# The first item's phase of a routed expert block, in another order on the engines

**Profiler page.** The page is one execution under the profiler, slowest core; times in us unless marked ns, Lnnn a source line. Parts: engine busy times, 40 slices in busy tenths (PEclk is TensorE's granted clock), DMA queues, the critical chain, the costliest instruction groups (busy, mean ns, idle before and its releaser), DMA issues.

```text
span 1449.3 us, 20109 instructions
## 1 busy us (share of the span) xinstructions
PE 1384.0 (95%) x6496; PEld 1123.2 (78%) x6496; DVE 1249.4 (86%) x1085; ACT 1001.6 (69%) x1004; POOL 264.8 (18%) x285
## 2 busy tenths in 40 slices
PE   7998769889999999999999999999999999999995
PEld 5787447767888888888888888888888888888884
DVE  6898866779999999999999989989998999998894
ACT  5246483556777777777777777777777777777773
POOL 3000000054211112211211111222212111212111
PEclk9999879999999999999999999999999999999998
DMA  8412106589999999999999999999999999999971
GB/s 248 172 39 88 30 1 247 192 248 306 411 395 389 380 369 367 380 383 362 378 371 360 374 363 372 377 371 376 363 374 374 372 361 368 378 363 375 368 263 22
DMA packets 96986, 446.79 MB, mean 308 GB/s; under 512 B 14912, under 2 KB 19024, under 8 KB 63936
## 3 DMA queue, kind: packets, MB, share of 16 engines
q1 hardware_dynamic: 82960, 422.86, 77.0%
q0 software_dynamic: 12000, 20.49, 5.6%
q10 hardware_dynamic: 2000, 3.10, 0.7%
HBM read 439.70 MB, written 22.43 MB: 319 GB/s over the span
## 4 chain that ended last, share of the span: by engine, by line
PE 89%; DVE 3%; ACT 2%; issue 2%; POOL 2%; DMA 1%; ACTq 0%; POOLq 0%; DVEq 0%
PE psum L1422 27%; PE psum L1424 27%; PE psum L1423 27%; PE psum L1774 2%; PE psum L1783 2%; POOL slot_table L526 1%; PE psum L1800 1%; DMA xg<-hn_rows,slot_i 1%; DVE acc L995 1%; PE psum L1522 1%; DVE prob L1074 0%; PE psum L1546 0%; PE psum L1430 0%; ACT uT_hi L625 0%; PE psum L1589 0%
## 5 line engine op out<-in xcount | busy, mean ns | idle before, releaser
L1271 DVE TENSOR_TENSOR wlo<-ring,whi 128x2048 fp32r<-128x2048 f32 x384 | 871.6, 2290 | 102.1 <-ACT whi L820 98.2
L820 ACT ACTIVATE whi<-ring 128x2048 fp32r<-128x2048 f32 x384 | 737.6, 1921 | 198.4 <-PE psum L1424 198.3
L1422 PE MATMUL psum<-whi,xT_hi 128*128 128x512 f32 x1024 | 403.4, 394 | 9.4 <-DVE xT_lo L1277 5.9
L1423 PE MATMUL psum<-whi,xT_lo 128*128 128x512 f32 x1024 | 399.8, 390 | 0.0
L1424 PE MATMUL psum<-wlo,xT_hi 128*128 128x512 f32 x1024 | 399.7, 390 | 0.0
L1422 PEld LDWEIGHTS psum<-whi,xT_hi 128*128 128x128 f32 x1024 | 192.7, 188 | 49.8 <-DVE xT_lo L1277 6.3
L1424 PEld LDWEIGHTS psum<-wlo,xT_hi 128*128 128x128 f32 x1024 | 192.8, 188 | 40.2
L1423 PEld LDWEIGHTS psum<-whi,xT_lo 128*128 128x128 f32 x1024 | 192.9, 188 | 38.7
L1422 PE MATMUL psum<-whi,aT_hi 128*128 128x512 f32 x512 | 203.0, 396 | 1.9 <-ACT y_sb L873 1.9
L1423 PE MATMUL psum<-whi,aT_lo 128*128 128x512 f32 x512 | 200.4, 391 | 0.0
L1424 PE MATMUL psum<-wlo,aT_hi 128*128 128x512 f32 x512 | 200.3, 391 | 0.0
(11 more groups left out here) (261 smaller groups left out, 1310.2 us busy)
## 6 DMA issues: line engine op xcount, KB each, us to landing
ring<-in_w_gate_up SPq DMA_DIRECT2D x256, 1024.0 KB, 7.9
ring<-in_w_down SPq DMA_DIRECT2D x128, 1024.0 KB, 7.1
ring<-in_w_in SPq DMA_DIRECT2D x9, 1024.0 KB, 13.4
ring<-in_w_out SPq DMA_DIRECT2D x4, 1024.0 KB, 5.0
h<-in_x SPq DMA_DIRECT2D x4, 512.0 KB, 5.3
hn_rows<-hn ACTq DMA_DIRECT2D x4, 512.0 KB, 2.8
out<-h POOLq DMA_DIRECT2D x4, 512.0 KB, 10.8
bias_rows<-rows_st SPq DMA_DIRECT2D x1, 1280.0 KB, 4.8
```

Source lines behind the costliest of these rows:

```text
L820: nc.scalar.activation(whi[:, hi_of(number), :], ring[:, slot(number), :], ACT.Copy).then_inc(hi_ready, 1)
L1271: TT(wlo[:, slot(number), :], ring[:, slot(number), :], whi[:, hi_of(number), :].bitcast(F32), ALU.subtract).then_inc(lo_ready, 1)
L1422: MM(o, s_hi, m_hi, start=first, stop=False)
L1423: MM(o, s_lo, m_hi, start=False, stop=False)
```

**Timings so far.**

| | before |
|---|---|
| median of three executions | 1450.36 us |
| profiled execution, its own time | 1450.94 us |
| its span in the trace | 1449.3 us |
| TensorE busy (matmul) | 1384.0 us, 95% |
| VectorE busy | 1249.4 us, 86% |
| ScalarE busy | 1001.6 us, 69% |
| GpSimd busy | 264.8 us, 18% |
| chain that ended last | PE 89%, DVE 3%, ACT 2%, issue 2%, POOL 2%, DMA 1% |

**Reference program.**

```python
logits = (xt @ router_w) + router_b
top_vals, top_idx = lax.top_k(logits, TOP_K)          # TOP_K = 4
gates = jax.nn.softmax(top_vals, axis=-1)
...                                                   # tokens sorted by expert, blocks of 128 (an item)
def expert_block(args):
    xblk, e = args
    gu = xblk @ w_gate_up[e] + b_gate_up[e]           # 1024 x 2048 weights
    gate = jnp.minimum(gu[:, 0::2], SWIGLU_LIMIT)
    lin = jnp.clip(gu[:, 1::2], -SWIGLU_LIMIT, SWIGLU_LIMIT)
    act = gate * jax.nn.sigmoid(SWIGLU_ALPHA * gate) * (lin + 1.0)
    return act @ w_down[e] + b_down[e]                # 1024 x 1024 weights
```

**Modification.** No product and no sum is changed; instructions stand in another order, and eight small ones on another engine.

- The high parts of chunks 1 and 2 are made earlier in ScalarE's order; the exponentials of the gates are then together, and two of the stores of normalised rows come a little later.
- The eight `sel0` operations go from VectorE to GpSimd, each pair as soon as its rows are chosen.
- On VectorE `split_xgT(0)` comes ahead of chunk 1's low part, `place()` comes behind chunk 2's, and each low part of chunks 3 to 8 one piece of small work earlier.
- ScalarE asks for a `Silu` on a spare value before the phase's end.
- TensorE turns the second item's rows after chunk 6 in place of the gates, which are turned after chunk 7; the two halves of the rows' split are told apart (`xgT_half`, `split_half`), and chunk 8 waits for the first half only, chunk 12 for the second.

```diff
--- before.py
+++ after.py
@@ -531,6 +531,12 @@
             pool.wait_ge(logits_done, T)
             pool.wait_ge(bhl_ready, 2)
             pool.dma_start(b_hl[:, :], b_split[:, :]).then_inc(bhl_moved, 16)
+            for t in range(T):
+                pool.wait_ge(rows_chosen, t + 1)
+                for e in range(1, AHEAD):
+                    nc.gpsimd.tensor_scalar(out=sel0[:, t, e - 1, :], in0=place_no[:, e, :], scalar1=pos[:, t, e:e + 1],
+                                            scalar2=mask[:, t, 0, e:e + 1], op0=ALU.is_equal, op1=ALU.mult).then_inc(sel0_ready, 1)
+            pool.wait_ge(xgT_done, 2)
             pool.wait_ge(sel0_ready, T * (AHEAD - 1))
             nc.gpsimd.memset(xg[:, :], 0.0).then_inc(xg_cleared, 1)
             pool.wait_ge(slot0_ready, 1)
@@ -830,26 +836,29 @@
             logits_out(1)
             root(2)
             turned(2)
-            store(2)
+            hi_item(0, 1)
             logits_out(2)
             root(3)
             turned(3)
+            store(2)
             logits_out(3)
+            hi_item(0, 2)
             store(3)
             act.wait_ge(chunk_used, N_FRONT)
             for part in range(3):
                 act.dma_start(b_dn[part * E:(part + 1) * E, :], b_down).then_inc(b_dn_loaded, 16)
             gates_exp(0)
             gates_exp(1)
-            hi_item(0, 1)
             gates_exp(2)
-            hi_item(0, 2)
             gates_exp(3)
+
+            def xgT_half(n, half):
+                act.wait_ge(xgT_done, 2 * n + half + 1)
+                nc.scalar.activation(xT_hi[:, half * 4:half * 4 + 4, :], bank(6 + half), ACT.Copy).then_inc(xgT_hi, 1)
 
             def xgT_out(n):
                 for half in range(2):
-                    act.wait_ge(xgT_done, 2 * n + half + 1)
-                    nc.scalar.activation(xT_hi[:, half * 4:half * 4 + 4, :], bank(6 + half), ACT.Copy).then_inc(xgT_hi, 1)
+                    xgT_half(n, half)
 
             def sigmoid(n):
                 act.wait_ge(up_done, n + 1)
@@ -897,13 +906,16 @@
             nc.scalar.activation(b_dhl[:, :], b_dn[:, :], ACT.Copy).then_inc(bdn_hi, 1)
             hi_item(0, UP - 1)
             hi_item(0, UP + 0)
+            hi_item(0, UP + 1)
+            nc.scalar.activation(spare, eps, ACT.Silu)
             act.wait_ge(gdT_done, 1)
             act.wait_ge(hn_stored, 16 * T)
             nc.scalar.activation(gate_hl[:, :, :], bank(4)[0:3 * E, :].rearrange("p (t c) -> p t c", t=T),
                                  ACT.Copy).then_inc(gate_hi, 1)
-            hi_item(0, UP + 1)
+            act.wait_ge(chunk_used, chunk(0, UP - 1) + 1)
+            xgT_half(1, 0)
             sigmoid(0)
-            xgT_out(1)
+            xgT_half(1, 1)
             body(0, first=True)
             act.wait_ge(items_ready, 1)
             last = act.value_load(last_item_i[0:1, 0:1], min_val=E - 1, max_val=ITEMS - 1)
@@ -1225,12 +1237,6 @@
                 TS(sel_rows[:, t, :], place_no[:, 0, :], pos[:, t, 0:1], mask[:, t, 0, 0:1], ALU.is_equal,
                    ALU.mult).then_inc(rows_chosen, 1)
 
-            def next_lists():
-                for t in range(T):
-                    for e in range(1, AHEAD):
-                        TS(sel0[:, t, e - 1, :], place_no[:, e, :], pos[:, t, e:e + 1], mask[:, t, 0, e:e + 1], ALU.is_equal,
-                           ALU.mult).then_inc(sel0_ready, 1)
-
             def place():
 
                 link(TT(prod[:, :, :, :], onehj[:, :, :, :], pos[:, :, :].unsqueeze(2).to_broadcast([P, T, TOPK, E]), ALU.mult))
@@ -1271,11 +1277,14 @@
                 TT(wlo[:, slot(number), :], ring[:, slot(number), :], whi[:, hi_of(number), :].bitcast(F32),
                    ALU.subtract).then_inc(lo_ready, 1)
 
+            def split_half(n, half):
+                dve.wait_ge(xgT_hi, 2 * n + half + 1)
+                TT(xT_lo[:, half * 4:half * 4 + 4, :], bank(6 + half).rearrange("p (k c) -> p k c", k=4),
+                   xT_hi[:, half * 4:half * 4 + 4, :].bitcast(F32), ALU.subtract).then_inc(xgT_ready, 1)
+
             def split_xgT(n):
                 for half in range(2):
-                    dve.wait_ge(xgT_hi, 2 * n + half + 1)
-                    TT(xT_lo[:, half * 4:half * 4 + 4, :], bank(6 + half).rearrange("p (k c) -> p k c", k=4),
-                       xT_hi[:, half * 4:half * 4 + 4, :].bitcast(F32), ALU.subtract).then_inc(xgT_ready, 1)
+                    split_half(n, half)
 
             nc.vector.tensor_reduce(out=fold[:, :], in_=ident[:, :].rearrange("p (j e) -> p e j", j=GROUPS), axis=AX.X, op=ALU.add)
             COPY(tri_r[:, :], tri[:, :])
@@ -1297,10 +1306,11 @@
             position(2)
             choose(3)
             position(3)
+            split_xgT(0)
             lo_item(0, 1)
-            split_xgT(0)
-            next_lists()
             lo_item(0, 2)
+            place()
+            lo_item(0, 3)
             dve.wait_ge(slot0_done, 1)
             TS(slot0_i[:, 1:AHEAD], bank(4)[:, 497:496 + AHEAD], float(NOWHERE), None, ALU.add).then_inc(slot0_ready, 1)
 
@@ -1386,22 +1396,22 @@
                 split_xgT(b + 2)
                 lo_item(b, 2 * UP + 3)
 
-            lo_item(0, 3)
+            lo_item(0, 4)
             flags()
-            lo_item(0, 4)
-            place()
+            lo_item(0, 5)
             places()
-            lo_item(0, 5)
+            lo_item(0, 6)
             items()
+            lo_item(0, 7)
             dense_gates()
-            lo_item(0, 6)
             pick(0, sel_up, sel_up_ready, None)
+            lo_item(0, UP + 0)
             down_bias_low()
-            lo_item(0, 7)
-            lo_item(0, UP + 0)
+            split_half(1, 0)
+            dve.wait_ge(bdn_ready, 1)
+            clip(0)
+            split_half(1, 1)
             gate_low()
-            clip(0)
-            split_xgT(1)
             lo_item(0, UP + 1)
             body(0, first=True)
             last = dve.value_load(last_item_i[0:1, 0:1], min_val=E - 1, max_val=ITEMS - 1)
@@ -1827,6 +1837,8 @@
                 for k in range(UP):
                     if k == 0:
                         pe.wait_ge(lin_ready, b + 1)
+                    if first and k == 4:
+                        pe.wait_ge(xgT_ready, 4)
                     if k == 6:
                         transpose_act(b)
                     use_up(b, UP + k, k)
@@ -1855,12 +1867,12 @@
                 if k == 4:
                     item_table()
                 if k == 6:
-                    turn_gates()
+                    transpose_xg(1)
+            pe.wait_ge(items_ready, 1)
+            turn_gates()
             pe.wait_ge(bhl_moved, 16)
             bias_up(0)
-            pe.wait_ge(items_ready, 1)
-            transpose_xg(1)
-            pe.wait_ge(xgT_ready, 4)
+            pe.wait_ge(xgT_ready, 3)
             body(0, first=True)
             last = pe.value_load(last_item_i[0:1, 0:1], min_val=E - 1, max_val=ITEMS - 1)
             with pe.Fori(1, last) as b:
```

**Forecast.** TensorE was taken as the bound, GpSimd as the other limit. Terms 2.1 + 3.2 + 3.1 - 1.7 gave 6.7 us; with the gather's wait mostly gone, 7.5 us was taken, predicting 1442.9 us, range 1439.5 to 1448.0.

**After the run.** About level: a run takes 0.42% less time than it did.

Timed side by side, the changed kernel took 1444.02 us (median, 1440.64 to 1446.37), the kernel before 1448.86 us (1446.66 to 1450.49): a ratio of 0.9958, 95% interval 0.9948 to 0.9969. By the ratio and its interval that is 4.5 to 7.5 us less, about 6.1 us; the two medians lie 4.8 us apart.

The account below looks back on a forecast made before the run.

Parts of the forecast that it names:

- What TensorE gains there reaches the end undiminished: First item's phase: TensorE, 89% of the chain and full from 360 us on, passes what it gains earlier to the end.
- The start, 2.1 us: Ahead of chunk 0: the first rows' high parts, copied at 285.44, could start near 283.3, and TensorE 2.1 us earlier.
- The low parts of chunks 5 to 7, 3.2 us: With place() in VectorE's gap and lists on GpSimd, these come in time: about 3.2 of 3.4 us of waits saved.
- The passage to chunk 8, 3.1 us: Turning the second item's rows inside the phase, with the 1.28 us table load drawn ahead, takes off about 3.1 us.
- the wait of 2.3 us that I had shrinking: Second item's other wait, 2.3 us: shrinks but doesn't vanish, because sigmoid and clip still follow the bias.
- 1.7 us back for low parts of chunks 9 and 10: TensorE reaches chunks 9 and 10 sooner than VectorE's low parts of 2.3 us each allow: about 1.7 us lost.
- The gather's wait of 1.8 us "mostly goes": Third item's gather: with stores starting 8 us earlier, near 297.4, TensorE's 1.8 us wait mostly goes.
- the terms' sum of 6.7 us: Whole change: 2.1 + 3.2 + 3.1 - 1.7 = 6.7 us gained, the gather's wait not included.
- The gain I forecast, 7.5 us: Whole kernel: gain between 6.7 and 8.5 us once the gather's wait mostly goes, taken as 7.5 us.
- The way to slower that I had named: Phase's end: serial chain behind chunk 7 and a delayed second gather idle TensorE over 10 us more, 1455 us.
- The second item's gather, which I had feared to be delayed: GpSimd: its list operations delay this gather, part of the slower case of 1455 us; slower by over 0.3% had chance 0.05.

**Why the prediction was right in its sum and wrong in two of its steps.**

(A chunk is 1 MB of weights; 0 to 7 are the first item's up chunks, 8 to 15 the second's, 16 to 19 the first item's down chunks. Times in the phase are counted from the last residual addition ahead of it.)

The main cause of the measured outcome: TensorE sets the time, and the change takes idle time away from it in the first item's phase. 6.67 us of that reached the end. The two large pieces are the earlier start (2.11 us, and 1.59 us more because chunk 0 then ran at full clock) and the waits for low parts ahead of chunks 5 and 6, which account for most of the 3.50 us between the starts of chunks 1 and 7. With the old start, the lists on VectorE and the rows turned behind the bias, so that VectorE's new order was the main thing left, the kernel took 0.9981 of the time before and gained 3.50 us from the last residual addition to the end. It also needed GpSimd's stores moved up: with just these held back by 8.9 us (0.8 us later than in the kernel before), TensorE waited 5.2 us for the third item's rows and the kernel took 1448.83 us, no less than the kernel before (ratio 1.0006).

- **"What TensorE gains there reaches the end undiminished": right in this pair of traces.** The gain was 6.68 us at chunk 20, and 6.67 us at the end, 1086 us later. Across all eight traces the time from chunk 23 to the end varies from 1076.5 to 1078.6 us; these two lie 0.01 us apart.
- **The start, 2.1 us: right (2.11), but with a part missing.** TensorE had stood 3.62 us ahead of chunk 0, and chunk 0 then took 4.45 us, at a granted clock of 0.50. The wait is 1.41 us now, the clock stays at 1.00, and chunk 0 takes 2.86 us: 1.59 us more, which I hadn't counted, although the trace of before has it (0.50 from 289 to 291 us; in a slice of 36.2 us, where the page shows a 9, it doesn't stand out). With the old start put back, chunk 0 again waited 3.62 us and took 4.36 us. The Trainium skill, "TensorE: Matmul & The Clock Gate", Part 1, says that the clock is granted by how busy the engine has been lately and knows two levels here; the rows agree (0.50 and 1.00).
- **The low parts of chunks 5 to 7, 3.2 us: right (3.50).** The way was a little other than I had it. That places and lists left VectorE's path was not enough and, for the lists, not needed. With the gap filled but chunk 6's low part still behind the items and the dense gates, chunk 6 waited 2.31 us and the kernel took 1449.17 us. What counts is that no low part stands behind a piece that waits for TensorE.
- **The passage to chunk 8, 3.1 us: wrong, 0.46 us.** This is the step that failed. I took the turning of the rows and a table load of 1.28 us off a path on which they did not stand: from the bias on, TensorE waits for the sigmoid (1.08 us) and the clip (1.28 us) in either order, and the wait of 2.3 us that I had shrinking grew to 2.47 us. From the start of the bias to chunk 8 passed 4.07 us before and pass 3.20 us now, because VectorE's split of the rows (1.29 us for both halves) no longer follows the clip; but the gates are now turned between chunk 7 and the bias, and from the start of chunk 7 to that of the bias pass 3.35 us instead of 2.94. The difference of the two is the 0.46 us. The turning costs 1.1 us of TensorE wherever it stands. Inside the phase it pushes chunk 7 back; behind the bias it fills time that is idle anyway. Put back behind the bias, it made chunk 8 start 0.50 us earlier, not 3 us later. The table load of 1.28 us had not stood in the way: before, it ended at 319.40 us, and ScalarE then stood idle for 0.25 us until the bias was done and the sigmoid could start. Its length is the one that the Trainium skill, "ScalarE: Activation LUTs", What ACT_TABLE_LOAD costs, gives (about 1283 ns).
- **1.7 us back for low parts of chunks 9 and 10: the size nearly right, the cause wrong.** Chunk 9 started 1.55 us later against chunk 8 than before, but no low part was waited for: after 2.47 us idle, TensorE ran chunk 8 at half the clock. The low parts' lag lies under it. When the gap was filled with spare transposes the clock stayed at 1.00, waits of 0.59 and 0.33 us for low parts appeared, and chunk 20 came 0.08 us earlier.
- **The gather's wait of 1.8 us "mostly goes": right, 1.29 us.** The stores started 8.1 us earlier by the count from the addition, as forecast (8), and the wait went. 0.79 us were given back between chunks 16 and 20, where TensorE, no longer held up, came too early for chunk 19's low part (0.38 us of waiting in the trace) and slowed around it. I hadn't foreseen that.

So 2.6 us of the passage were missing, and they were made up for by 1.59 us of the clock at chunk 0, which I hadn't counted, by 0.5 us net of the gather's wait, which I had added only behind the sum, and by 0.3 us more than forecast at chunks 5 to 7. That the terms' sum of 6.7 us stands next to the 6.67 us of the traces is partly luck. The gain I forecast, 7.5 us, was a little too large, and the 1442.9 us started from a median of 1450.36 us for the kernel before, which took 1448.86 us when timed beside the changed one (1444.02 us). The way to slower that I had named, a serial chain behind chunk 7, was there in kind, since the chain behind the bias is what kept the passage long, but from the bias on it was 0.87 us shorter than before. The second item's gather, which I had feared to be delayed by the lists on GpSimd, was issued 2.7 us earlier.

What the move of the lists to GpSimd was worth is shown only in part. On VectorE the eight operations take 2.13 us, on GpSimd 6.24 us, and by the trace their being back on VectorE cost 0.6 us in the phase. The end came 3.6 us later, and the rest of that came through GpSimd's own chain: the slots of the second item were ready later, so the stores started 1.9 us later, but the 16 stores also took 2.3 us longer to issue, for which the edit gives no reason, and TensorE waited 2.9 us for the third item's rows. The Trainium skill, "GPSIMD Engine Reference", 4.1 Engine selection, gives elementwise work to VectorE; by the durations the trace agrees (780 ns against 334 ns for one). Here GpSimd had nothing else to do at that time, and VectorE had.

What stays open: how much of the lists' 3.6 us is repeatable, because the issue time of a store varied from 0.98 to 3.06 us within one trace; and the change without its turning inside the phase, 0.5 us better by the trace, was not told from the changed kernel by its time.

**What to carry to other kernels.**

An engine that works strictly in order should do what the bottleneck will need next before any piece that itself waits for the bottleneck. Filling an idle stretch was worth nothing here while such a piece still stood in front. Before counting the removal of work as a gain, ask what the bottleneck waits for at that point, and whether the work stands beside that wait. And when several pieces are moved, count every chunk's start from a fixed event in both traces: it separates gains of 0.5 us that the total time, with a spread of 4 us between executions, can't show.

**What the runs showed of the hardware.**

- An idle stretch of TensorE can cost more than its length. After 3.62 us idle ahead of chunk 0, and after 2.47 us ahead of chunk 8, the clock fell to 0.50, and the next chunk took 1.6 us more. After 1.41 us ahead of chunk 0 it stayed at 1.00, and also after the 2.31 us ahead of chunk 8 in the kernel before.
- The length of the idle stretch did not decide this alone. After 2.31 us ahead of chunk 6, with only VectorE's gap filled in the kernel before, the clock fell to 0.50. With the rows turned behind the bias TensorE was idle for 1.82 us ahead of chunk 8 in two kernels: in the changed one the clock fell to 0.50 and chunk 8 took 4.45 us, in the one with the old start it stayed at 1.00 and chunk 8 took 3.64 us, 0.58 us of waiting for chunk 9's low part included.
- Counted from one instruction, the traces repeat to a few hundredths of a microsecond: chunk 5 starts at 30.69, 30.70, 30.73 and 30.71 in the changed kernel and the three variants that are the same up to there. The spread between executions lies ahead of the phase (the addition comes at 267.7 to 273.7) and, less, in the loop (1076.5 to 1078.6 us from chunk 23 to the end).
- While GpSimd's list operations ran, small VectorE operations beside them took longer: the `sel_rows` at 283.29 took 0.45 us, and 0.34 us in the same kernel with the lists back on VectorE; the `onehj` 2 us ahead of it 0.42 us instead of 0.29.
